# Eight modulation blocks moved to VectorE, and the recurrence's falls copied by ScalarE

**Profile.** One profiled execution on the slowest core, in us unless ns is written; L12 is line 12 of the kernel. 1 busy time (PEld: TensorE's weight loads), 2 busy tenths in 40 slices (PEclk: granted clock), 3 DMA queues, 4 the chain that ended last, 5 costly groups with the idle time before them and its releaser, 6 DMA issues.

```text
span 2652.4 us, 33704 instructions
## 1 busy us (share of the span) xinstructions
PE 2459.0 (93%) x13758; PEld 1967.3 (74%) x13758; DVE 1545.1 (58%) x2428; ACT 947.9 (36%) x1699; POOL 190.3 (7%) x149
## 2 busy tenths in 40 slices
PE   4998898989999999989998889999989989989997
PEld 2875565678888888868886767877768866858765
DVE  4256578638757576665426578878753256363464
ACT  3355556523222121234233332322344135343352
POOL 0000001002101011100000011101100000000010
PEclk8999899999999999999999999999989989999899
DMA  6233200022332332211120144454321120112301
GB/s 233 80 120 114 84 1 1 9 87 88 100 115 98 118 109 95 99 56 64 64 80 1 43 141 157 164 168 145 127 64 59 63 75 1 48 40 86 109 1 64
DMA packets 65994, 223.61 MB, mean 84 GB/s; under 512 B 7216, under 2 KB 10928, under 8 KB 65072
## 3 DMA queue, kind: packets, MB, share of 16 engines
q1 hardware_dynamic: 63648, 214.65, 24.0%
q10 hardware_dynamic: 2192, 6.82, 0.7%
HBM read 219.34 MB, written 2.10 MB: 83 GB/s over the span
## 4 chain that ended last, share of the span: by engine, by line
PE 82%; DVE 9%; ACT 4%; DMA 3%; POOL 1%; issue 1%; SPq 0%; ACTq 0%; DVEq 0%
PE pair L1084 21%; PE pair L1085 20%; PE pair L1086 20%; PE pair L1251 5%; PE side L1300 3%; PE pair L1287 2%; DMA RAW<-in_w 2%; DVE T L1950 2%; ACT T L1697 1%; PE side L1287 1%; PE pair L1110 1%; DVE ACC L1939 1%; DVE WL L1799 1%; PE pair L763 1%; PE pair L1262 1%
## 5 line engine op out<-in xcount | busy, mean ns | idle before, releaser
L1084 PE MATMUL pair<-HH,WH 128*128 128x512 f32 (+1 forms) x2496 | 887.3, 355 | 44.6 <-DVE HL L1958 36.5
L1085 PE MATMUL pair<-HL,WH 128*128 128x512 f32 (+1 forms) x2496 | 872.7, 350 | 0.0
L1086 PE MATMUL pair<-HH,WL 128*128 128x512 f32 (+1 forms) x2496 | 871.9, 349 | 0.0
L1799 DVE TENSOR_TENSOR WL<-RAW,WH 128x1024 fp32r<-128x1024 f32 (+4 forms) x286 | 314.2, 1099 | 524.3 <-ACT WH L1399 513.8
L1399 ACT CAST WH<-RAW 128x1024 fp32r<-128x1024 f32 (+4 forms) x286 | 271.4, 949 | 889.3 <-DMA RAW<-in_w 887.0
L1084 PEld LDWEIGHTS pair<-HH,WH 128*128 128x128 f32 x2496 | 478.7, 192 | 129.7 <-DVE HL L1958 48.5
L1086 PEld LDWEIGHTS pair<-HH,WL 128*128 128x128 f32 x2496 | 479.4, 192 | 59.8
L1085 PEld LDWEIGHTS pair<-HL,WH 128*128 128x128 f32 x2496 | 480.5, 192 | 58.3 <-issue 1.2
L1939 DVE SCALAR_TENSOR_TENSOR ACC<-MODW,CVF,ACC 128x512 f32<-128x512 f32 x336 | 305.5, 967 | 0.0
L1084 PE MATMUL pair<-DH,WH 128*128 128x512 f32 (+1 forms) x624 | 227.9, 365 | 11.8 <-POOL DL L2311 10.4
L1085 PE MATMUL pair<-DL,WH 128*128 128x512 f32 (+1 forms) x624 | 220.8, 354 | 0.0
(11 more groups left out here) (317 smaller groups left out, 2563.7 us busy)
## 6 DMA issues: line engine op xcount, KB each, us to landing
RAW<-in_w SPq DMA_DIRECT2D x250, 512.0 KB, 3.5
MODW<-in_w SPq DMA_DIRECT2D x96, 512.0 KB, 4.3
RAW<-in_w SPq DMA_DIRECT2D x48, 384.0 KB, 3.0
RAW<-in_w SPq DMA_DIRECT2D x16, 256.0 KB, 2.6
DFL<-in_dft_lat ACTq DMA_DIRECT2D x4, 1024.0 KB, 7.2
X<-in_x SPq DMA_DIRECT2D x1, 3072.0 KB, 15.9
out_x<-X SPq DMA_DIRECT2D x8, 256.0 KB, 2.0
RAW<-in_w SPq DMA_DIRECT2D x8, 192.0 KB, 2.4
```

Of the source, the lines that this page charges most:

```text
L1084: mm(out[0:j.m, c:e], wh[k], a, start=k == 0, stop=False)
L1085: mm(out[0:j.m, c:e], wh[k], b, start=False, stop=False)
L1086: ins = mm(out[0:j.m, c:e], wl[k], a, start=False, stop=k == j.k - 1)
L1799: TT(WL[:, j.n % NRING, 0:c], RAW[:, j.n % NRING, 0:c], WH[:, j.n % NRING, 0:c].bitcast(F32), ALU.subtract).then_inc(*dve.mark("lo", j.n))
```

**Timings so far.**

- median of three runs: 2659.6 us
- the profiled execution's own time: 2654.18 us
- its span: 2652.4 us
- granted TensorE clock, mean: 0.965 of full
- TensorE (PE) busy: 2459.0 us, 93%
- VectorE (DVE) busy: 1545.1 us, 58%
- ScalarE (ACT) busy: 947.9 us, 36%
- GpSimd (POOL) busy: 190.3 us, 7%
- chain that ended last: PE 82%, DVE 9%, ACT 4%, DMA 3%

**Reference program.**

```python
# modulation: a vector times a matrix of 1024 x 6144, for the tokens and for the context
mod_lat = (jnp.dot(jax.nn.silu(c), ada_w[layer]) + ada_b[layer])[:, None, :]
mod_ctx = jnp.dot(jax.nn.silu(c_ctx), ada_w[layer]) + ada_b[layer]
sh1, sc1, gt1, sh2, sc2, gt2 = jnp.split(mod_lat, 6, axis=-1)
...
x = x + gt1 * out_lat
x = x + gt2 * conv_ffn(modulate(rmsnorm(x, norm2_g[layer]), sh2, sc2), ...)
...
# layer 1, the recurrence over chunks, in both directions
num = w_inter[..., None] * jnp.einsum('bhvd,bhtd->bhtv', C, qc) + jnp.einsum('bhts,bhsv->bhtv', s, vc)
C_new = decay[..., None, None] * C + jnp.einsum('bhs,bhsv,bhsd->bhvd', w, v, k)
```

**Modification.** Two of the five groups of `ada` jobs of the low-rank stage (eight jobs) become eight `mod` blocks in front of the 48 of layer 1 in the feed-forward stage of layer 0; in the first two groups of its down projection every column, not every second, now takes a block. In the recurrence ScalarE copies each spread of falls out of PSUM into a free part of HX, and GpSimd multiplies the queries with the copy; the next spread waits for the copy only. The three copies that make BAND for the window attention move from the start of the attention to behind the last `silu` job of GA.

```diff
-def mod_jobs(src, layer, blk, groups):
+def mod_jobs(src, layer, blk, groups, first=0):
...
-            for c in range(groups) for q in range(4)]
+            for c in range(first, groups) for q in range(4)]
...
-        room = j.kind == "val" or (j.kind == "gate" and (j.more["i"] % 2 or j.more["g"] == 0)) or (j.kind == "addx" and j.more["col"] % 2)
+        room = j.kind == "val" or (j.kind == "gate" and (j.more["i"] % 2 or j.more["g"] == 0)) or (j.kind == "addx" and (j.more["col"] % 2 or (j.layer == 0 and j.more["step"][2] < 2)))
...
-    ph.append(stream(mixed(even, ada_jobs("ada_w", 0, 0, 28, 48), 1, ahead=True)))
+    ph.append(stream(mixed(even, ada_jobs("ada_w", 0, 0, 28, 40), 1, ahead=True)))
...
-    ph.append(stream(with_mods(ffn_jobs(0, 0), mod_jobs("ada_w", 1, 1, 12))))
+    ph.append(stream(with_mods(ffn_jobs(0, 0), mod_jobs("ada_w", 0, 0, 12, 10) + mod_jobs("ada_w", 1, 1, 12))))
...
+    def fall(d):
+        return HX[:, 6 + d, :]
...
         def falls(i, d):                                        # TensorE
             if (i, d) != (0, 0):
-                pe.wait_ge(*step("qa", i - (d == 0), 1 - d))
+                pe.wait_ge(*step("fallread", i - (d == 0), 1 - d))
             spread(side[0], i, d, AROW[:, 0:LAT]).then_inc(*pe.mark("ma", i, d))
...
         def outs(h):                                            # TensorE
...
+            pe.wait_ge(*step("qa", i, 1))
...
     def mlstm_act(act, A):
+        def falls(i, d):
+            act.wait_ge(*step("ma", i, d))
+            if i:
+                act.wait_ge(*step("qa", i - 1, d))
+            A(fall(d), side[0][:, :], AF.Copy, scale=1.0).then_inc(*act.mark("fallread", i, d))
+
+        falls(0, 0)
+        falls(0, 1)
         for i in range(4):
...
             act.also("state0", i)
+            if i + 1 < 4:
+                falls(i + 1, 0)
+                falls(i + 1, 1)
...
-        def queries(i, d):                                      # VectorE
-            dve.wait_ge(*step("ma", i, d))
-            TT(QA[:, i, d, :], LQ[:, i, :], side[0][:, :], ALU.mult).then_inc(*dve.mark("qa", i, d))
...
         weights(0)
-        queries(0, 0)
-        queries(0, 1)
         for i in range(4):
             if i + 1 < 4:
                 weights(i + 1)
             chain(i)
-            if i + 1 < 4:
-                queries(i + 1, 0)
-                queries(i + 1, 1)
...
+                        if j.kind == "silu" and (j.more["dst"], j.more["at"]) == ("GA", 3):
+                            dve.wait_ge(*step("hlo", f"s{j.layer}", 1, POOL_LO[-1]))
+                            V.tensor_copy(BAND[:, 0, :], IDENT).then_inc(*dve.mark())
+                            V.tensor_copy(BAND[:, 1:3, :], CONST[:, 5:7, :]).then_inc(*dve.mark())
+                            V.tensor_copy(BAND[:, 3, :], ONES).then_inc(*dve.mark("band", f"win{j.layer}"))
...
-                if w != "even":
-                    V.tensor_copy(BAND[:, 0, :], IDENT).then_inc(*dve.mark())
-                    V.tensor_copy(BAND[:, 1:3, :], CONST[:, 5:7, :]).then_inc(*dve.mark())
-                    V.tensor_copy(BAND[:, 3, :], ONES).then_inc(*dve.mark("band", w))
...
+            elif p[0] == "mlstm":                               # GpSimd
+                for i in range(4):
+                    for d in range(2):
+                        pool.wait_ge(*step("fallread", i, d))
+                        nc.gpsimd.tensor_tensor(QA[:, i, d, :], LQ[:, i, :], fall(d), ALU.mult).then_inc(*pool.mark("qa", i, d))
```

More of the change, by code:

```diff
@@ L743, in scores @@
             if h == 1:
-                pe.wait_ge(*step("qa", 3, 1))
+                pe.wait_ge(*step("fallread", 3, 1))
             if h >= 2:
@@ L1922, in mod_block @@
             blk, g, q = j.more["blk"], j.more["group"], j.more["q"]
-            if (blk, g, q) == (1, 0, 0):
+            if j.b == 0:
                 dve.wait_ge(*step("pv", "even", len(attn_pairs("even")) // 2 - 1))
@@ L1926, in mod_block @@
                 dve.wait_ge(*step("mt", HEADS - 1))
-            if q == 0 and g >= 2:
+            if q == 0 and g >= 2 and blk:
                 dve.wait_ge(*step("strips", blk, g - 2))
+            if q == 0 and g < 2 and blk == 1:
+                dve.wait_ge(*step("strips", 0, 10 + g))
             if q == 0 and g < 2 and blk == 3:
@@ L1976, in scale_stage @@
                 c = modcol(blk) + 8 * g
-                b = (PARAMS["ada_b"] + 48 if blk == 1 else PARAMS["mod_b"] + (blk - 2) * 24) + 4 * g
+                b = (PARAMS["ada_b"] + 48 * blk if blk < 2 else PARAMS["mod_b"] + (blk - 2) * 24) + 4 * g
                 dve.wait_ge(*step("acol", blk, g))
@@ L2326, in _ @@
                     sp.wait_ge(*step("pv", "even", len(attn_pairs("even")) // 2 - 1))
-                if j.b == 48:
+                if j.more["blk"] == 2 and j.more["group"] == 0 and j.more["q"] == 0:
                     sp.wait_ge(*step("hmix", HEADS - 1))
```

**Estimate beforehand.** Hand-over chains bound the low-rank stage, VectorE's product and fall the recurrence's turns, dense TensorE the feed-forward stage. Terms -5 -5 -1 +2.5 = -8.5 us of 2659.6 gave 2651 us, 8 in 10 between 2641 and 2660.

**After the run.** The kernel needs nearly the same time, 0.49% less.

| | before | after |
|---|---|---|
| median of nine runs each | 2659.6 us (2648.95 to 2664.96) | 2643.23 us (2638.79 to 2648.81) |
| ratio, 95% interval | | 0.9951 (0.9937 to 0.9965) |
| profiled execution, its span | 2654.18 us, 2652.4 us | 2638.79 us, 2637.0 us |

A forecast was written before the change was run, and what follows sets the result against it.

The forecast's parts named there:

- under half a per cent: Whole kernel: gain under half a per cent, because most of what leaves TensorE was hidden; within 0.5% was given 0.68.
- The recurrence, forecast -5 us: Recurrence: VectorE's product and second fall leave each of three turns; 6.8 us, less GpSimd's slowing of VectorE, gives 5 us.
- the discount for GpSimd: Recurrence: GpSimd's products beside VectorE take part back, as VectorE's sums take 1.0 us beside GpSimd; 6.8 becomes 5 us.
- product and fall at 6.8 us: Recurrence: 1.7 to 2 us off each of three turns and about as much at the start, 6.8 us.
- The low-rank stage, forecast -5 us: Low-rank stage: 1.5 to 2 us off per removed group, a little over 1 us for strips; gain 5 us.
- ScalarE's copy and the sums of each group hold the third PSUM pair: Low-rank stage's end: ScalarE's copy (0.61 us), transposes and result stand in the hand-over chain; 1.5 to 2 us per group.
- the wait for the output weights stays at 4.78 us: Low-rank stage: 4.78 us wait stays, since output weights are asked for only when a token-major job returns its slot.
- The feed-forward stage, forecast +2 to +2.5 us: Feed-forward stage, TensorE dense: two more column sums cost 1.0 us each, 2 to 2.5 us in all.
- the eight blocks fit into VectorE's idle time: Feed-forward stage: the eight moved blocks, about 4 us each, fit into VectorE's idle time.
- the way to a slower kernel that the forecast named: Down projection: consecutive blocks delay VectorE's splits, stalling TensorE 2 us in eight columns; GpSimd eats recurrence's gain: 2664 us.
- The earlier band, forecast -1 us: Window attention: making BAND earlier saves about 1 us in all.

**Why the prediction was right in its places and too small in its sizes.**

The forecast was 2651 us, 8.5 us less than before, with 2641 to 2660 as the range; measured were 2643.23 us, and a ratio that stands for 13.0 us (9.3 to 16.8). The time lies in the range, but the forecast gain lies below the measured interval: two terms of the sum were too small. That the change is under half a per cent was called the likeliest case; with 0.49% measured (0.35 to 0.63) that is a matter of luck. The main cause of the gain is two waits of TensorE of nearly the same weight: in the recurrence it no longer waits for VectorE's product before it spreads the next falls (from the first spread to the first product of the score maxima, called the states here, 34.9 us became 26.7, of which the products behind, the heads, give 1.6 us back), and in the low-rank stage two groups of modulation no longer hold PSUM and ring slots in front of the attention (from the keys' first result to the first attention score 61.0 us became 54.3). The feed-forward stage takes about 3 us of it back.

**The recurrence, forecast -5 us, is -8.2 us, net -6.6 us.** The step that failed is the discount for GpSimd. The forecast put product and fall at 6.8 us, 1.7 to 2 us in each of three turns and as much at the start. It took 1.8 us off, because VectorE's modulation sums take longer beside GpSimd in the feed-forward stage (1015 ns on average, 746 ns between 720 and 770 us where GpSimd is idle). Measured were 6.0 us in the three turns and 0.7 us at the start, nearly 6.8 us again (the start was put too high, and TensorE's clock helped in the turns, which is luck), and the discount did not come. GpSimd's eight products were busy for 10.2 us, nine of the 24 links of the chain of states on VectorE ran wholly beside them, and these took 338 to 346 ns, against 339 to 348 for the links before. The links before:

```profile
L944 DVE SCALAR_TENSOR_TENSOR CST<-CST,NE,pair 128x129 f32<-128x129 f32 x16 | 4.9, 343 | 3.1 <-ACT CST L817 3.1
```

and after, with GpSimd's products:

```profile
L2315 POOL TENSOR_TENSOR QA<-LQ,HX 128x512 f32<-128x512 f32 x8 | 10.2, 1271 | 196.9 <-ACT HX L824 196.9
L957 DVE SCALAR_TENSOR_TENSOR CST<-CST,NE,pair 128x129 f32<-128x129 f32 x16 | 4.9, 343 | 2.5 <-ACT CST L831 2.5
```

With the products back on VectorE and GpSimd idle the stretch was 26.6 us, so GpSimd cost it nothing. The operands differ: in the feed-forward stage VectorE reads MODW and ACC, both from SBUF; here one of the two tiles is in PSUM (pair). The Trainium skill, GPSIMD Engine Reference, section Specifications, says that GpSimd shares its SBUF interfaces with VectorE, with contention when VectorE's instruction has two SBUF inputs. The trace agrees on both sides: 1015 against 746 ns with two, 343 and 343 ns with one.

The second thing that the forecast left out is TensorE's clock, and it came in twice, with opposite signs. The states ran at 0.90 of it on average before and at 1.00 after; behind the third turn, where no product of the queries stands, the clock took 1.5 us off (0.70 of it before, 1.00 after, with 1.8 us of waits in both). In the turns TensorE was busy for 16.0 us before and 14.7 us after. In all the states' busy time fell by 2.8 us (24.68 to 21.89) and the waits by 5.4 us; what made the clock rise is not shown. The last heads, which no instruction of the change moved, ran at 0.72 instead of 0.81 and took 1.6 us longer; why is open too. That these two nearly cancel is luck: the net gain is close to the forecast's 6.8 us without its discount.

That the release of the bank was the reason, as the forecast said, is shown: with the product back on VectorE, but reading ScalarE's copy, the states took 26.6 us and the kernel 2643.92 us. With the recurrence's part alone the kernel took 2647.72 us against 2657.39.

**The low-rank stage, forecast -5 us, is -6.7 us.** The forecast's reason, that ScalarE's copy and the sums of each group hold the third PSUM pair, carries most of it: with the eight loads left in the ring, each with one small product, and only the sums taken out the stretch fell by 4.7 us. The step that failed is that the wait for the output weights stays at 4.78 us. It fell to 3.38 us and ended 4.4 us earlier in the stage. Counted from the last result of the keys, VectorE's split of these weights came after 14.1 us in the old kernel and after 10.7 us with the change. The bytes alone did not do it: with the last eight loads cut to a sixteenth it was 14.2 us. The sums alone did little: with the loads left in and the sums taken out it was 13.3 us. Most of it came only without these jobs in the ring of four slots. ScalarE's waits for weights in the whole stretch tell the same: 12.5 us before, 12.4 and 12.5 us in these two kernels, 5.8 us after the change. The forecast had seen that a slot must come back first; it had not seen that with every second job at the stage's end gone the weights come sooner. Whether it is the slots or, once the sums are gone, the bytes of these loads that are worth the last 2.0 us of the 6.7 is not separated. From the split to the first score it is another 2.3 us less (6.8 to 4.5; with the loads left in and the sums out 4.9), as the last group's result no longer stands between. The rest, 1.1 us, lies among the keys.

**The feed-forward stage, forecast +2 to +2.5 us, is about +3 us.** Two sums cost 1.9 us of TensorE by their rows, and the stage took 595.1 against 592.1 us. It varies by itself: with the old blocks there it took 592.0 us in the kernel with the recurrence's part alone and 594.5 us in the one with the last eight low-rank loads cut to a sixteenth. That the eight blocks fit into VectorE's idle time holds: TensorE was busy for 69.40 of 70.00 us where every column of the down projection took one, and its waits in the whole stage are 13.6 us against 13.4. So the way to a slower kernel that the forecast named, 2 us of stall in each of eight columns, did not come.

**The earlier band, forecast -1 us, is about -0.6 us.** The wait of TensorE for it, 2.5 and 2.0 us before, is gone after, but TensorE then waits 1.89 and 1.41 us for the result that stood in front of the copies on VectorE. From the last product to the first maximum of each attention the trace shows 3.22 and 3.51 us after, against 3.76 and 4.16 us with the blocks alone moved: 0.5 and 0.6 us. In the first attention this does not reach the exponentials on ScalarE, which begin 4.36 us behind the last product after and 4.27 us with the blocks alone moved, right behind the loads that ScalarE issues there; in the second they begin after 4.24 against 4.88 us. That is the step that failed here: ScalarE was not ready sooner in the first of the two places. No kernel with the band's move alone was run.

The terms sum to -6.7 + 3.1 - 6.6 - 0.6 = -10.8 us, inside the interval of the measured ratio.

**What to carry to other kernels.**

Where an engine waits for a PSUM bank, look for an idle engine that can copy the bank out, and ask not how long the product behind it takes but what the product stands behind in its engine's order: here 5.4 us of products cost nothing in the same place once the bank was free without them. Jobs that share a ring of load slots can cost more than their products: here eight jobs that kept their loads and one small product each still cost 2.0 us in front of the attention. The next stage's weights are asked for only when a slot comes back, so read the waits for loads at the end of the stage before calling such jobs hidden. A slowdown of one engine beside another that was measured with one kind of operands should not be carried to instructions with other operands. And where a wait is taken away, look for the next one behind it, as for ScalarE behind the earlier band.

**What the runs showed of the hardware.**

GpSimd's product of two SBUF tiles of 128x512 takes 1271 ns, VectorE's product of the same tiles 689 ns (683 ns with one of them in PSUM); GpSimd takes 1.84 times as long, and its products did not slow VectorE's instructions with an operand in PSUM that ran beside them (343 ns in both kernels). The Trainium skill, GPSIMD Engine Reference, section Engine selection, puts elementwise work with two inputs at about twice VectorE's time, which this agrees with.

TensorE's granted clock moved between neighbouring stretches: the states gained (0.90 to 1.00 on average), the last heads behind them lost (0.81 to 0.72) although no instruction of theirs was changed, and gave back 1.6 us of the recurrence's gain. In all three profiles with the new falls the heads took 70.4 to 70.5 us, in all four with the old ones 68.8.
